# A hybrid decoder step on eight cores: the first stage reordered, with lighter loads, merged sample steps and early gates

**Profiler page.** The page is one execution under the profiler, slowest core; times in us unless marked ns, Lnnn a source line. Parts: engine busy times, 40 slices in busy tenths (PEclk is TensorE's granted clock), DMA queues, the critical chain, the costliest instruction groups (busy, mean ns, idle before and its releaser), DMA issues.

```text
span 804.7 us, 14743 instructions; the slowest of 8 cores (791.4 to 804.7 us)
## 1 busy us (share of the span) xinstructions
PE 754.0 (94%) x4798; PEld 438.4 (54%) x4798; DVE 543.7 (68%) x1162; ACT 353.2 (44%) x741; POOL 107.2 (13%) x186
## 2 busy tenths in 40 slices
PE   8969776989999999999989999999999999999995
PEld 3534433456666665544656666544566666664452
DVE  2287448976666664676775565887686656668995
ACT  3375524445445453677545455100355555532222
POOL 5031401200000000111210100000301001001111
PEclk9989878999999999999999999999999999999998
DMA  8992976222222214854992311486942232104662
GB/s 190 187 288 51 165 136 158 38 32 46 35 40 27 41 27 124 230 132 94 241 163 27 53 28 17 73 281 233 165 73 42 40 53 41 14 1 154 214 212 105
DMA packets 55850, 85.91 MB, mean 107 GB/s; under 512 B 28927, under 2 KB 29439, under 8 KB 55758
## 3 DMA queue, kind: packets, MB, share of 16 engines
q0 software_dynamic: 16128, 29.24, 23.8%
q1 hardware_dynamic: 39358, 55.13, 23.4%
q10 hardware_dynamic: 288, 0.59, 0.3%
HBM read 88.84 MB, written 19.49 MB: 135 GB/s over the span
## 4 chain that ended last, share of the span: by engine, by line
PE 81%; DMA 6%; ACT 4%; issue 3%; DVE 3%; POOL 2%; POOLq 0%; DVEq 0%; ACTq 0%; SPq 0%
PE ps L456 81%; DMA hT<-Sx 2%; ACT junk L477 2%; DMA Sx<-wpk 2%; POOL rs L593 2%; DMA Mr<-wpk 1%; DVE X L487 1%; ACT Fr L477 1%; DMA X<-xp 1%; DVE X L495 1%; ACT Sx L477 0%; PE ps L621 0%; PE ps L721 0%; DVE Pr L487 0%; DVE Mr L487 0%
## 5 line engine op out<-in xcount | busy, mean ns | idle before, releaser
L477 ACT ACTIVATE Fr<-ps 128x344 f32<-128x344 f32 (+2 forms) x397 | 181.1, 464 | 250.4 <-PE ps L456 233.7
L456 PE MATMUL ps<-hT,Rg 128*128 128x344 f16 x1440 | 244.4, 309 | 3.3 <-ACT Fr L477 3.1
L487 DVE TENSOR_TENSOR Fr<-Fr,ps 128x344 f32<-128x344 f32 (+2 forms) x366 | 180.0, 510 | 85.5 <-ACT Fr L477 77.5
L456 PE MATMUL ps<-Sx,Rg 128*128 128x344 f16 x1080 | 190.2, 311 | 2.8 <-DVE Rg L487 2.2
L456 PEld LDWEIGHTS ps<-hT,Rg 128*128 128x128 f16 x1440 | 140.5, 98 | 74.8 <-issue 5.1
L456 PEld LDWEIGHTS ps<-Sx,Rg 128*128 128x128 f16 x1080 | 104.7, 98 | 59.2 <-issue 8.1
L487 DVE TENSOR_TENSOR X<-X,ps 128x512 f32<-128x512 f32 (+1 forms) x128 | 84.4, 684 | 25.7 <-PE ps L456 23.2
L477 ACT ACTIVATE Fr<-Fr 128x344 f16<-128x344 f32 x138 | 67.2, 488 | 48.5 <-DVE Fr L487 46.0
L456 PE MATMUL ps<-Mr,Pr 128*128 128x512 f16 x352 | 81.8, 379 | 0.4 <-DVE X L487 0.3
L487 DVE TENSOR_TENSOR Pr<-Fr 128x344 f16<-128x344 f16 x132 | 44.2, 337 | 54.9 <-ACT Fr L477 50.3
L593 POOL TENSOR_TENSOR rs<-ss,mhalf 128x1 f32<-128x1 f32 (+1 forms) x68 | 47.2, 695 | 254.0 <-ACT junk L477 210.4
(11 more groups left out here) (106 smaller groups left out, 562.9 us busy)
## 6 DMA issues: line engine op xcount, KB each, us to landing
Rg<-wpk POOLq DMA_DIRECT2D x60, 256.0 KB, 4.3
X<-xp SPq DMA_DIRECT2D x22, 512.0 KB, 9.1
X<-xd SPq DMA_DIRECT2D x20, 512.0 KB, 5.0
Mr<-wpk POOLq DMA_DIRECT2D x34, 256.0 KB, 11.0
yp<-X SPq DMA_DIRECT2D x16, 512.0 KB, 2.7
Pr<-xp SPq DMA_DIRECT2D x10, 512.0 KB, 12.7
xd<-Pr SPq DMA_DIRECT2D x10, 512.0 KB, 8.3
xd<-X SPq DMA_DIRECT2D x10, 512.0 KB, 3.9
```

The lines of the kernel that those rows point to most:

```text
L456: ins = e.matmul(out=ap, lhsT=l, rhs=rr, start=(start and i == 0), stop=(stop and i == len(pairs) - 1), skip_group_check=more)
L477: return e.activation(out=P.r(out), in_=P.r(in_), func=func, scale=scale, **kw)
L487: return P.add(eng, lambda e: e.tensor_tensor(out=P.r(out), in0=P.r(a), in1=P.r(b), op=op), reads=[a, b], writes=[out], dur=vdur(n, per), ...
```

**Timings so far.**

- measured, median of 3: 814.07 us (806.58 to 817.77)
- profiled execution, time: 806.2 us
- span of its slowest core (core 3): 804.7 us (cores 791.4 to 804.7)
- TensorE matmul busy: 754.0 us, 94%
- VectorE, ScalarE, GpSimd busy: 543.7, 353.2, 107.2 us
- chain that ended last: TensorE 81%, DMA 6%, ScalarE 4%, issue 3%, VectorE 3%, GpSimd 2%
- mean granted TensorE clock of the core: 0.978

**Computes.**

```python
h = rmsnorm(x, g_mix)
proj = h @ w_in                      # columns: a 512, u 512, v 512, gate_a 1024, gate_b 1024
u, v = gelu(proj[u]), rmsnorm(gelu(proj[v]), g_v)
p = trailing_mean(a, windows 2, 4, 8, 16) - a          # per group of 128 channels
pa = einsum('btgc,gcd->btgd', p, w_pool) * s_pool
sg = u * (tril(w_s) @ v in chunks of 128 tokens + b_s) # per group of 128 channels
merged = sigmoid(proj[gate_a]) * (pa @ w_pool_out) + sigmoid(proj[gate_b]) * (sg @ w_gmlp_out)
x = x + merged @ w_out
h2 = rmsnorm(x, g_ffn)
x = x + (silu(h2 @ w_gate) * (h2 @ w_up)) @ w_down
y = rmsnorm(x, g_final)
```

**Modification.** Constant rows `gmix` and `bs` are loaded as one row each and copied to 128 partitions by a matmul with a row of ones; `gv` is loaded for 16 rows, and the prompt's v is scaled per channel where the spatial gating is evicted. Tiles 8 to 11 are turned by TensorE instead of the transposing DMA. The four sample steps of `a` and of `u` are merged into one each. Each norm sum stands in a 16-byte granule of its own. `po` weights are loaded and folded into `Wp` earlier. The gate units of the first three channel blocks run token block by token block, and their weights are loaded earlier; other loads and stores move (`nps`, `go`, `wo`, the stores of x, the first `wd` group). The diff, cut to its core:

```diff
+        on = memset('dve', ones[0:1, :], 1.0, -9.0)
         xload(0, -10.0)
         dma('act', ident_f[:, :], cst[:, C_ID:C_ID + 128], 'c0', 65536, -10)
-        dma('act', gmix, cst[:, C_GMIX:C_GMIX + 1024], 'c1', 524288, -9)
+        dma('act', gmix[0:1, :], cst[0:1, C_GMIX:C_GMIX + 1024], 'c1', 4096, -9.9)
+        dma('act', bs_row[0:1, :], cst[0:1, C_BS:C_BS + 512], 'c4', 4096, -9.8)
         for t in range(1, 4):
             xload(t, -10.0 + 0.1 * t)
...
-        dma('pool', bs_repf, cst[:, C_BS:C_BS + 512], 'c4', 262144, 0.35, after=[x_dma[0]])
         for g in range(4):
             wd_[('u', g)] = load(('u', g), spare[:, g, :], 'w%d' % (8 + g), 0.3 + 0.01 * g, after=[x_dma[0]])
 
-        def cload(dst, c0, n, sem, prio, after):
-            dma('sp', dst, cst[:, c0:c0 + n], sem, n * 512, prio, after=[after])
-
-        cload(gv, C_GV, 512, 'c2', -9.65, wd_[('a', 1)])
-        cload(csm[:, 0:76], C_SM, 76, 'c3', -9.64, wd_[('a', 1)])
-        cload(mask, C_MASK, 128, 'c7', -9.63, wd_[('a', 3)])
-        cload(ws_rawf, C_WS, 512, 'c8', -9.62, wd_[('v', 0)])
-        cload(stbf, C_STB, 1024, 'c9', -1, wd_[('u', 3)])
...
+        def cload(dst, c0, n, sem, prio, after, R=128):
+            dma('sp', dst, cst[:R, c0:c0 + n], sem, n * 4 * R, prio, after=[after])
+
+        cload(csm[:, 0:80], C_SM, 80, 'c3', -9.64, wd_[('a', 1)])
+        cload(mask, C_MASK, 128, 'c7', -9.63, wd_[('v', 1)])
+        cload(ws_rawf, C_WS, 512, 'c8', -9.62, wd_[('v', 1)])
+        cload(gv[:NSMP, :], C_GV, 512, 'c2', -9.61, wd_[('u', 2)], NSMP)
+        cload(wp_rawf, C_WP, 512, 'c10', -1.2, wd_[('u', 3)])
+        cload(stbf, C_STB, 1024, 'c9', -1.1, wd_[('u', 3)])
         cload(self_, C_SEL, 128, 'c11', -1, wd_[('u', 3)])
+        for g in range(4):
+            wd_[('po', g)] = load(('po', g), mgo[:, g, :], 'w%d' % (12 + g), 0.4 + 0.01 * g, after=[wd_[('u', 1)]])
...
+        def spread(row, dst, n):
+            for c in range(0, n, 512):
+                pt = PT()
+                mm(pt, lambda p: p[:, :], [(ones[0:1, :], row[0:1, c:c + 512])], -9.0)
+                act(dst[:, c:c + 512], PV(pt, lambda p: p[:, :]), AF.Copy, -9.0)
+        spread(gmix, gmix, 1024)
+        spread(bs_row, bs_repf, 512)
 
         col = [0]
 
         def newcol():
             col[0] += 1
-            assert col[0] <= NCOL
-            return col[0] - 1
+            return (col[0] % (NCOL // 4)) * 4
...
-                vstt(vtok[:, t % 8, :], Fb[:R, fi, 0:512], r, gv[:R, :], ALU.mult, ALU.mult, prio, 512)
+                act(vtok[:, t % 8, :], Fb[:R, fi, 0:512], AF.Copy, prio, scale=r, n=512)
...
+        def u_sample(prio):
+            pt, ps = PT(), PT()
+            rh = [hT[:, k, SEQ:TOK] for k in range(8)]
+            uw = [U(('u', g)) for g in range(4)]
+
+            def um(e, p):
+                ins = None
+                for g in range(4):
+                    for k in range(8):
+                        ins = e.matmul(out=p[:, g * 16:(g + 1) * 16], lhsT=uw[g][:, k * 128:(k + 1) * 128], rhs=rh[k],
+                                       start=(k == 0), stop=(k == 7))
+                return ins
+            pe_multi(pt, um, prio, 50.0, rh + uw, 32)
+            fi = 2 + fu[0]
+            fu[0] = 1 - fu[0]
+            fs = Fb[:, fi, 0:64]
+            act(fs, PV(pt, lambda p: p[:, 0:64]), AF.Gelu_apprx_tanh, prio, n=64)
...
+            vtt(s4, PV(ps, lambda p: p[:, :].bitcast(F16)[:, 0:64].rearrange("p (g t) -> p g t", g=4)), bc(w00rep),
+                ALU.mult, prio, 64)
+            vtt(s4, s4, bc(b0rep), ALU.add, prio, 64)
+            vtt(sgT[:, :, SEQ:TOK], s4, fs.rearrange("p (g t) -> p g t", g=4), ALU.mult, prio, 64)
...
+        def a_sample(prio):
+            pt = PT()
+            rh = [hT[:, k, SEQ:TOK] for k in range(8)]
+            aw = [U(('a', g)) for g in range(4)]
+
+            def am(e, p):
+                ins = None
+                for g in range(4):
+                    for k in range(8):
+                        ins = e.matmul(out=p[:, g * 16:(g + 1) * 16], lhsT=aw[g][:, k * 128:(k + 1) * 128], rhs=rh[k],
+                                       start=(k == 0), stop=(k == 7))
+                return ins
+            pe_multi(pt, am, prio, 50.0, rh + aw, 32)
+            act(aTs[:, :, :], PV(pt, lambda p: p[:, 0:64].rearrange("p (g t) -> p g t", g=4)), AF.Copy, prio, n=64)
...
-                vtt(sv, sv, bs_rep[:, g:g + 1, :].to_broadcast([128, 4, 128]), ALU.add, prio, 512)
...
+            vstt(sv, sv, gvT[:, g:g + 1], bs_rep[:, g:g + 1, :].to_broadcast([128, 4, 128]), ALU.mult, ALU.add,
+                 prio, 512)
...
-        xg = {4: ('v', 2), 5: ('v', 3), 6: ('u', 0), 7: ('u', 1), 8: ('u', 2), 9: ('u', 3)}
...
+        xg = {4: ('a', 1), 5: ('a', 3), 6: ('v', 1), 7: ('v', 3), 8: ('u', 0), 9: ('u', 2)}
...
-                    norm(t, gmix, base - 85.0 + 0.1 * (t % 4), t >= 8)
+                    norm(t, gmix, base - 85.0 + 0.1 * (t % 4), t >= 12)
...
-                dma('sp', nps[:, 0:14, :], st3[:, 1:15, :], 'q0', 458752, 30.0, after=[x_dma[9]])
                 norm(NT, gmix, base + 15.0, False)
+                for g in range(4):
+                    vts(wpTb[:, g, :], wp_raw[:, g, :], spT[:, g:g + 1], None, ALU.mult, ALU.bypass, base + 50.0, 128)
+                for g in range(4):
+                    for h in range(2):
+                        pt = PT()
+                        mm(pt, lambda p: p[:, :], [(wpTb[:, g, :], U(('po', g))[:, h * 512:(h + 1) * 512])], base + 58.0)
+                        act(Wp[:, g, h * 512:(h + 1) * 512], PV(pt, lambda p: p[:, :]), AF.Copy, base + 58.0,
+                            scale=1.0 / 2 ** (g + 1))
+                a_sample(base + 55.0)
...
-                segs = [(b * 512, 512)] if b else [(0, 128), (128, 128), (256, 256)]
-                if b == 2:
-                    segs.append((SEQ, NSMP))
+                segs = [[(0, 128), (128, 128), (256, 256)], [(512, 256), (768, 256)], [(1024, 512)], [(1536, 512)]][b]
...
+            if b == 2:
+                u_sample(base + 45.0)
...
-        def ring_load(u0, u1, s, prio, after=()):
+        def ring_load(u0, u1, s, prio, after=(), tprio=None):
             load(u0, Rg[:, s, 0:1024], 'r%da' % s, prio, after)
-            load(u1, Rg[:, s, 1024:2048], 'r%db' % s, prio, after)
+            ld = load(u1, Rg[:, s, 1024:2048], 'r%db' % s, prio, after)
             r = Rg[:, s, :]
             B11, B21, B12, B22 = r[:, 0:512], r[:, 512:1024], r[:, 1024:1536], r[:, 1536:2048]
             T1, T2, T4 = r[:, 2048:2560], r[:, 2560:3072], r[:, 3072:3584]
+            prio = tprio or prio
...
+        Gl = []
         for g in range(4):
-            load(('go', g), mgo[:, g, :], 'w%d' % (12 + g), 990.0 + g, [x_dma[NT - 1]])
+            Gl.append(load(('go', g), mgo[:, g, :], 'w%d' % (12 + g), 990.0 + g))
         Bd = {}
         for j in range(NJ):
             ssum(j, 995.0 + j)
-        for d in range(8):
-            Bd[d] = ring_load(('ga', d), ('gb', d), d % 3, 1000.0 + 10 * d, [x_dma[NT - 1]])
+        dma('sp', nps[:, 0:14, :], st3[:, 1:15, :], 'q0', 458752, 999.0, after=[Gl[3]])
+        for d in range(3):
+            Bd[d] = ring_load(('ga', d), ('gb', d), d, 0.6 + 0.01 * d, [x_dma[NT - 1]], 996.0 + d)
+        for j in range(NJ):
+            for d in range(3):
+                gate_unit(d, j, Bd[d], 1000.0 + 3 * j + d)
+        for k in range(4):
+            load(('wo', k), spare[:, k, :], 'w%d' % (8 + k), 1900.0 + k)
+        load(('wo', 4), mgo[:, 0, :], 'w12', 1901.0)
+        for d in range(3, 8):
+            Bd[d] = ring_load(('ga', d), ('gb', d), d % 3, 1000.0 + 10 * d)
             for j in range(NJ):
                 gate_unit(d, j, Bd[d], 1000.0 + 10 * d + j)
-            if d == 0:
-                for k in range(4):
-                    load(('wo', k), spare[:, k, :], 'w%d' % (8 + k), 1900.0 + k)
             if d % 2 == 1:
...
-            if n_ >= 10:
+            if 10 <= n_ < 12:
...
+                        if gi == 0 and f == 3:
+                            for i_ in range(12, 17):
+                                xstore(wo_order[i_], 2990.0 + i_, Bf[f]['ld'])
                     ffn_unit(row(f), j, Bf[f], base + n_)
                     n_ += 1
-                    if n_ == 9:
-                        raw, B = wd_load(nf, fr, base + 40.0, [tlast])
+                    if n_ == (15 if gi == 0 else 9):
+                        raw, B = wd_load(nf, fr, base + 40.0, [Bf[4]['ld']] if gi == 0 else ())
```

More of the change, by code:

```diff
@@ L45 @@
 C_B0 = C_W00 + 4
-C_BS = C_B0 + 4
+C_GVT = C_B0 + 4
+C_BS = C_GVT + 4
 C_GF = C_BS + 512
@@ L387, in build_nc @@
         tmp16 = sb("tmp16", [128, 16], F32)
-        stmp = sb("stmp", [128, 16], F32)
+        stmp = sb("stmp", [128, 64], F32)[:, :]
         samT = sb("samT", [128, 128], F32)
@@ L393, in build_nc @@
         spT = csm[:, 64:68]
+        gvT = csm[:, 76:80]
         w00rep = csm[:, 68:72]
@@ L428, in build_nc @@
         wsb = mt(528)
```

(57 more changed lines are left out.)

**Effect.** The edit saved 3.6% of the run time.

The kernel after takes 0.9638 of the time of the kernel before (95% interval 0.9564 to 0.9712), faster by over 2%: of the 814.07 us that makes 784.6 us. Four runs took 781.46 to 785.06 us.

The account below looks back on a forecast made before the run. The prediction took stage one to be bound by what reaches TensorE; 13 us of idle time, 6 of clock, 3 for loads and 2 for norm sums and later transfers made 24 us of 814, or 790 us, range 774 to 806 us.

Parts of the forecast that it names:

- The place: Stage one, which the chain of waits runs until about 167 us; there TensorE is bound by what reaches it.
- 13 in the sum: Of TensorE's 23.3 us idle between 40 and 60 us and 80 and 140 us, 13 us are given back.
- the wait for the first weights: In stage one, the other long piece of the chain beside the transposing transfer: the first weights, 16.17 us.
- the one for loads: Constants about 1 MB smaller save 6 us at 168 GB/s, of which 3 us on the path.
- The clock term: In the same stage-one stretches, 6 us won of up to 12.4 us that TensorE's lower granted clock costs.
- The smaller loads: Two constants as one row, a third as 16 rows, about 1 MB less: 3 us on the path.
- The norm sums: A 16-byte granule for each norm sum; together with transfers of the later stages this gives 2 us.
- later stages: Transfers of the later stages, counted together with the norm sums, give 2 us.
- The step itself: With norm sums apart, ScalarE's next square need not wait for GpSimd's power, 7.4 us in ten waits.
- the first gates fill the holes: In stage one, first gates needing only part of the tokens and early-loaded weights fill remaining TensorE holes; no separate size.
- The way to a slower kernel: Gate products before last projections wait on TensorE, ScalarE delays banks: some 10 us added, 825 us; slower by over 2%: 0.08.

**Why the prediction was right on the time and wrong on one of its terms.**

The forecast was 790 us; the measured ratio of 0.9638 makes 784.6 us of the 814.07 us. Its sum gave back 13 us of TensorE's idle time, 6 us of what its lower clock cost, 3 us for smaller loads and 2 us for norm sums and later transfers. The place was right: all of the gain is made in stage one. On the slowest core the wait for the last output weights begins at 285.6 us instead of 312.6 us, 27.0 us earlier, and from there to the end the kernel after takes 5.6 us more, not less.

**The main cause.** Two things made most of it, both waits for transfers. Tiles 8 to 11 had been turned by the transposing DMA, which landed late: its longest transfer took 16.81 us, TensorE stood for 8.2 us, and its granted clock was 0.80 on average between 85 and 132 us, so part of that stretch ran at 1.2 GHz. With only these tiles moved to TensorE the kernel before took 0.9837 of its time (some 13 us won); with only them put back, the kernel after lost some 21 us, and all eight cores waited for the transfer. The second is the order of loads. Four loads of `w_pool_out`, 2 MB, were the first that GpSimd issued, at 1.63 us, and the first projection weights came behind them: 16.7 us from issue to landing, against 8.7 us once the loads were held back. Putting them first again cost the kernel after some 13 us (ratio 0.9796) and made the weights take 16.0 us; holding them back gave some 9 us to a kernel before that already had the turned tiles and the separated sums. Each of these gains and losses is uncertain by 4 to 9 us.

Over the eight cores the wait for the output weights began at 305.1 us in the mean before, at 295.2 us with only the tiles moved, at 290.9 us with the norm sums separated and the `w_pool_out` loads held back as well, and at 285.2 us after. Why the transposing transfer was slow is not shown. Ten weight loads for the stage behind, which GpSimd issued between 88 and 99 us, took 15 to 16 us in the median too; whether moving those would have freed the transfer was not tried.

**Idle time and clock.** On the slowest core TensorE's idle time up to the wait for the output weights fell from 30.84 to 13.66 us. That is 17.2 us, against 13 in the sum. Its busy time fell from 281.7 to 271.9 us, and 7.1 us of that are matmuls on zeros, 17.7 us before and 10.6 us after. They filled the wait for the first weights and count as busy, so the forecast, which read idle time from busy shares of later stretches, had this part of the early start in no term but the one for loads.

The clock term came out near its 6 us. Of the 12.4 us that the forecast read as the most that the clock could cost, a part fell on time in which TensorE stood still, where a low clock costs nothing: from 100 to 110 us the granted clock was 0.50, but TensorE started only at 105.07 us. Three groups of products in the kernel before ran at that level in whole or in part (start us, us; x counts the matmuls):

```profile
58.72 3.62 PE L456 MATMUL ps<-Sx,hT 128*128 128x512 f16 x8
105.07 9.55 PE L456 MATMUL ps<-hT,Sx 128*128 128x512 f16 x32 [8.22 <-DMA hT<-Sx]
129.27 3.57 PE L456 MATMUL ps<-hT,Pr 128*128 128x512 f16 x8 [0.43 <-DVE Pr L487]
```

Groups of the same size in the kernel after, at a granted clock of 1.00:

```profile
77.46 7.07 PE L460 MATMUL ps<-hT,Sx 128*128 128x512 f16 x32
95.43 1.89 PE L460 MATMUL ps<-hT,Pr 128*128 128x512 f16 x8
```

The three are 1.7, 2.5 and 1.7 us longer, 5.9 us together. (The busy time without the zeros fell by only 2.7 us, because the change also adds turns and the spreading of rows, some 4 us.) Before each of the three falls TensorE had stood idle most of the time. So a wait is paid twice, once standing and once in the products behind it: here 8.2 us and 2.5 us.

**The smaller loads: the step that failed.** The sum gave 3 us to the 1 MB less of constants. With the big loads and the old order of the x tiles put back, the kernel after took 0.9654 of the kernel before, the same as without, and its first product started at 15.7 us instead of 15.2 us. The early start was there to be priced, but under another line of the diff: the one dependence that holds the `w_pool_out` loads back. The forecast had named the wait for the first weights, but it priced transfers only by bytes and did not look at which load was issued first. That the total still came near is in part luck: the idle time and the early start gave more than their terms, and made up for this one.

**The norm sums.** They were counted within 2 us for sums and later stages. Alone on top of the turned tiles they gave nothing (0.9861 against 0.9837, with overlapping intervals); with the sums put side by side again the kernel after took 0.9762 (0.9705 to 0.9818, from two runs), some 10 us more. The step itself, that ScalarE's square would no longer wait for GpSimd's power, held: 7.4 us of such waits went. But ScalarE got the v scaling, and this waits for the same power in order: 5.8 us in eight waits in the same stretch. With the sums side by side ScalarE waits for the power no longer in all than with them apart (7.2 against 7.1 us from 10 to 150 us), so the 10 us are not these waits. The scheduler had planned a different order, with ten more matmuls on zeros, and TensorE waited 1.8 to 4.7 us for the first weights, against at most 0.8 us with the sums apart; what made the loss is open.

**Early gates and later stages.** That the first gates fill the holes is not what the trace shows: in stage one sixteen gate matmuls run ahead of the last projections in the kernel after, in two groups, and sixteen did so in the kernel before. The moved loads and stores behind the gates bring nothing to be seen: from the wait for the output weights to the end the kernel after takes 497.7 us, the kernel before 492.1 us, and the kernel before with the turned tiles alone, which has the old later stages, 498.3 us. Neither was run by itself.

**What stays open.** Turned tiles, separated sums and held `w_pool_out` loads together make the kernel before 0.9747 of its time, some 20 us; the change makes 0.9638. Of the remaining 9 us the merged u sample step is a part: split again, block 2 ends 4.7 us later and the output weights come 3.0 us later. The v scaling, the early gates and the sample step of `a` were not tried alone. The single effects do not add up: taken out one by one, tiles, loads and sums cost 21 + 13 + 10 us of a gain of 29 us. One overlap is on record: with the `w_pool_out` loads alone held back in the kernel before, no core waited for the transposing transfer in block 2, and the slowest of cores 0 to 3 took some 9 us less.

The way to a slower kernel, gate products put ahead of late tiles, did not come: apart from 2.1 us before the first matmuls on zeros, TensorE's longest waits up to the output weights are 2.6 us in all for weights of u and 1.8 us for tiles that VectorE writes.

**What to carry to other kernels.**

Read the first lines of each DMA-issuing engine's timeline before pricing loads by bytes. In this program a load that waits for nothing was issued first whatever priority it was given, and 2 MB that nobody needed before 91 us pushed back the first products by 4 to 6 us. Do not take a high busy share for useful work where filler matmuls run: they hid 7.1 us here. A transposing transfer that TensorE stands for is best priced with the slow products behind it, and on every core, since three of the eight waited for it here. When several waits may hide behind each other, try each both alone in the kernel before and taken out of the kernel after; here the two gave 13 and 21 us for one edit and 0 and 10 us for another, though the uncertainty of such differences is nearly as large.

**What the runs showed of the hardware that was not expected.**

The same transposing transfers land at different times on different cores of one execution. In the kernel before, the longest of a core took 17.0 and 16.8 us on cores 0 and 3, and 8.0 to 9.9 us on the other six; TensorE waited 9.9 and 8.2 us for them on these two, 1.0 us on core 4 and not at all on the rest. The two cores that waited longest are also the two whose wait for the output weights begins last (312.05 and 312.58 us, of a spread from 300.05 us); but core 6, which did not wait for hT, is late as well (308.13 us), so the transfer is not the whole of the spread. It depends on what comes before: with the `w_pool_out` loads held back, and nothing else changed, no core waited, and with the transposing DMA put back into the kernel after, all eight did, 10.1 to 15.6 us. After the change the eight cores lie within 4.4 us. What decides which cores are late was not tried.
